# Six masked score blocks summed on VectorE ahead of the products with V

### What is the reference?

```python
o_inter = einsum('bhck,bhkv->bhcv', q_c * exp(b), state)
decay   = exp(where(mask, b[t] - b[s], 0.0)) * mask_f
scores  = einsum('bhtsk,bhsk->bhts', q_c[:, :, :, None, :] * decay, k_c)
o       = o_inter + einsum('bhts,bhsv->bhtv', scores, v_c)
...
return o[:bsz] + flip(o[bsz:])        # forward plus backward
```

### What does the change do?

Part 1 now has the block against the other tile first, and the masks' order follows. `first_sum` adds the four masked blocks of part 0 into one block, which lies behind the three of part 1 (in the first unit, where both parts share a buffer, by two adds, of 256 and 128 columns; elsewhere by one reduction). `second_sum` then reduces the two level blocks of part 1 and that sum to one block in `SUMS`. `weighted` runs once for a head and tile: one product of the other tile's V with the cross block, and one of this tile's V with the sum. Order and semaphores follow.

```diff
--- before.py
+++ after.py
@@ -72,10 +72,13 @@
 
 
 assert len(PAIRS[0]) == 4
-TAKEN = [{0: (), 1: (), 2: (), 3: (0,), 4: (), 5: (4, 1), 6: (5, 2), 7: (6, 3), 8: ()}.get(g, (g - 2,))
-         for g in range(NGROUP)] + [(NGROUP - 2, NGROUP - 1)]
-TAKEN_AT = {g: n + 1 for n, g in enumerate(g for turn in TAKEN for g in turn)}
-SUMS = [PART_OF[:g + 1].count(0) for g in range(NGROUP)]
+
+
+PAIR_OF = [PART_OF[:g].count(PART_OF[g]) for g in range(NGROUP)]
+NPAIR = NGROUP // 2
+FIRST_OF = {g: g - (4 if g < 8 else 1) for g in range(NGROUP) if PART_OF[g] == 1}
+TAKEN = [tuple(x for x in (g - 2,) if x >= 0 and PART_OF[x] == 1) for g in range(NGROUP)]
+TAKEN += [tuple(x for x in (NGROUP - 2, NGROUP - 1) if PART_OF[x] == 1)]
 GROUP0 = [sum(GROUPS_OF[:u]) for u in range(6)]
 
 
@@ -88,7 +91,8 @@
     masks = [same(SUB) * (s <= t) / SUB_SCALE ** 2, same(SUB) * (s >= t) / SUB_SCALE ** 2]
     for m in LEVELS + (CHUNK,):
         masks.append(same(2 * m) * ((s // m) != (t // m)))
-    for n, m in enumerate(masks + [np.ones((P, P))]):
+    masks.insert(4, np.ones((P, P)))
+    for n, m in enumerate(masks):
         c[:, O_MASK + n * P:O_MASK + (n + 1) * P] = m
     c[:, O_ID:O_ID + P] = np.eye(P)
     c[:, O_IOTA:O_IOTA + P] = t
@@ -210,6 +214,7 @@
         SCALE = sb("SCALE", [P, NT, P])
         WARM = sb("WARM", [P, 2])
         HST = sb("HST", [P, 4, 16])
+        SUMS = sb("SUMS", [P, 4, P])
         ZB = sb("ZB", [1, 512], BF16)
         RT = sb("RT", [P, 24, 16])
         IDX = sb("IDX", [P, NT, 8], U32)
@@ -269,6 +274,8 @@
         decayed_ready = sem("decayed_ready")
         score_full = sem("score_full")
         masked = sem("masked")
+        halved = sem("first_scores_halved")
+        first_summed = sem("first_scores_summed")
         summed = sem("summed")
         av_done = sem("av_done")
         osq = sem("head_squares")
@@ -589,19 +596,12 @@
                     last.then_inc(score_full, 1)
 
                 def weighted(g):
-                    (_, _, _, head), t, part = [x for unit in SCORES for x in unit][g]
+                    (_, _, _, head), t, _ = [x for unit in SCORES for x in unit][g]
                     n = L * NGROUP + g
-                    if part:
-                        pe.wait_ge(masked, n + 1)
-                    else:
-                        pe.wait_ge(summed, L * SUMS[-1] + SUMS[g])
-                    sources = [[t, t], [t, t, 1 - t]][part]
-                    o = head_output(head, t)
-                    for c, s in enumerate(sources):
-                        last = mm(o, masked_scores(L, n)[:, c * P:(c + 1) * P], V[:, s, head * P:(head + 1) * P],
-                                  start=(part == 0 and c == 0), stop=(part == 1 and c == 2),
-                                  skip_group_check=True)
-                    last.then_inc(av_done, 1)
+                    pe.wait_ge(summed, L * NPAIR + PAIR_OF[g] + 1)
+                    o, a, dv = head_output(head, t), masked_scores(L, n), slice(head * P, (head + 1) * P)
+                    mm(o, a[:, 0:P], V[:, 1 - t, dv], start=True, stop=False, skip_group_check=True)
+                    mm(o, SUMS[:, n % 4, :], V[:, t, dv], start=False, stop=True, skip_group_check=True).then_inc(av_done, 1)
 
                 g = 0
                 for u in range(6):
@@ -616,9 +616,9 @@
 
                         groups = [[(xb[dims, 1, d, at], xb[dims, 0, d, at]) for d in range(2)] +
                                   [(xb[dims, s, 0, at], xb[dims, s, 1, at]) for s in (2, 3)],
-                                  [(xb[dims, 4, 0, at], xb[dims, 4, 1, at]),
-                                   (xb[dims, 6, 0, at], xb[dims, 5, 1, at]),
-                                   (xb[dims, 7, cross, 0:P], xb[dims, 7, cross, P:2 * P])]]
+                                  [(xb[dims, 7, cross, 0:P], xb[dims, 7, cross, P:2 * P]),
+                                   (xb[dims, 4, 0, at], xb[dims, 4, 1, at]),
+                                   (xb[dims, 6, 0, at], xb[dims, 5, 1, at])]]
                         if i == 1:
                             pe.wait_ge(decayed_ready, 10 * n + 10)
                         scores(g, groups[i])
@@ -915,7 +915,7 @@
 
             def head_squares(L, bank, unit):
 
-                act.wait_ge(av_done, L * NGROUP + GROUP0[unit] + GROUPS_OF[unit])
+                act.wait_ge(av_done, L * NPAIR + (GROUP0[unit] + GROUPS_OF[unit]) // 2)
                 for head in (2 * bank, 2 * bank + 1):
                     for t in range(NT):
                         n = 4 * bank + 2 * t + head % 2
@@ -1418,25 +1418,48 @@
                         dve.wait_ge(masks_in, 16)
                     w = 384 if PART_OF[g] else 512
                     dve.wait_ge(score_full, n + 1)
-                    if g >= 4:
-                        dve.wait_ge(av_done, L * NGROUP + TAKEN_AT[g - 4])
+                    if g >= 4 and PART_OF[g - 4] == 1:
+                        dve.wait_ge(av_done, L * NPAIR + PAIR_OF[g - 4] + 1)
+                    elif g >= 4:
+                        dve.wait_ge(first_summed, L * NPAIR + PAIR_OF[g - 4] + 1)
                     elif L:
-                        dve.wait_ge(av_done, L * NGROUP)
+                        dve.wait_ge(av_done, L * NPAIR)
                     tt(masked_scores(L, n)[:, 0:w], psum[4 + n % 4][:, 0:w], CST[:, O_MASK + PART_OF[g] * 512:][:, 0:w],
                        ALU.mult).then_inc(masked, 1)
 
-                def add_up(g):
+                def add_up(to, source, first, count):
+
+                    blocks = source[:, first * P:(first + count) * P].rearrange("p (m t) -> p t m", m=count)
+                    return nc.vector.tensor_reduce(to, blocks, mybir.AxisListType.X, ALU.add)
+
+                def first_sum(g):
+
+                    n, source = L * NGROUP + g, L * NGROUP + FIRST_OF[g]
+                    dve.wait_ge(masked, source + 1)
+                    if g >= 8:
+                        dve.wait_ge(av_done, L * NPAIR + PAIR_OF[g - 4] + 1)
+                    a = masked_scores(L, source)
+                    if source % 4 == n % 4:
+                        tt(a[:, 0:2 * P], a[:, 0:2 * P], a[:, 2 * P:4 * P], ALU.add).then_inc(halved, 1)
+                        dve.wait_ge(halved, len(PAIRS[0]) * L + PAIR_OF[g] + 1)
+                        tt(a[:, 3 * P:4 * P], a[:, 0:P], a[:, P:2 * P], ALU.add).then_inc(first_summed, 1)
+                    else:
+                        add_up(masked_scores(L, n)[:, 3 * P:4 * P], a, 0, 4).then_inc(first_summed, 1)
+
+                def second_sum(g):
 
                     n = L * NGROUP + g
                     dve.wait_ge(masked, n + 1)
-                    a = masked_scores(L, n)
-                    tt(a[:, 0:256], a[:, 0:256], a[:, 256:512], ALU.add).then_inc(summed, 1)
+                    dve.wait_ge(first_summed, L * NPAIR + PAIR_OF[g] + 1)
+                    add_up(SUMS[:, n % 4, :], masked_scores(L, n), 1, 3).then_inc(summed, 1)
 
                 for u in range(6):
                     for g in range(GROUPS_OF[u]):
+                        if PART_OF[GROUP0[u] + g] == 1:
+                            first_sum(GROUP0[u] + g)
                         mask(GROUP0[u] + g)
-                        if g and PART_OF[GROUP0[u] + g - 1] == 0:
-                            add_up(GROUP0[u] + g - 1)
+                        if PART_OF[GROUP0[u] + g] == 1:
+                            second_sum(GROUP0[u] + g)
                         if u == 0:
                             difference(1 + g // 4, g % 4)
                         elif g < 4 and u < 4:
```

### What did one profiled run look like?

How to read it: one execution, slowest core, us unless ns; L and a number is a source line. 1 busy time by engine, 2 the same in 40 slices (tenths; PEclk the granted TensorE clock), 3 DMA queues, 4 the chain that set the end, 5 groups by cost and what they waited for, 6 DMA issues and landing times.

```text
span 1769.2 us, 24821 instructions
## 1 busy us (share of the span) xinstructions
PE 1674.7 (95%) x9449; PEld 1479.3 (84%) x9449; DVE 1360.8 (77%) x1291; ACT 1078.9 (61%) x1083; POOL 126.3 (7%) x160
## 2 busy tenths in 40 slices
PE   7989799999899788799999999999999999999987
PEld 7978699999899677688888888888888888888877
DVE  5587845444547977698898998998998988988974
ACT  6542543344545335577777777777777777777764
POOL 0036400000000860000000000000000000000000
PEclk9985899999999689799999999999999999999998
DMA  9620145555455004399999999999999999999960
GB/s 325 210 72 1 55 148 181 188 190 167 143 167 167 1 1 164 122 373 363 357 357 342 373 361 343 374 353 347 370 362 349 357 340 380 348 351 371 360 237 24
DMA packets 180916, 446.45 MB, mean 252 GB/s; under 512 B 8044, under 2 KB 82424, under 8 KB 180856
## 3 DMA queue, kind: packets, MB, share of 16 engines
q1 hardware_dynamic: 180856, 445.61, 70.7%
HBM read 444.54 MB, written 1.05 MB: 252 GB/s over the span
## 4 chain that ended last, share of the span: by engine, by line
PE 61%; DVE 4%; ACT 1%; issue 1%; DVEq 0%; ACTq 0%
PE bank L499 18%; PE bank L501 18%; PE bank L500 18%; PE bank L706 2%; PE bank L716 1%; PE bank L601 1%; PE bank L588 1%; PE bank L523 1%; DVE X L1321 1%; DVE X L1425 1%; DVE X L1334 0%; ACT W L866 0%; PE bank L735 0%; PE bank L736 0%; DVE X L1344 0%
## 5 line engine op out<-in xcount | busy, mean ns | idle before, releaser
L1243 DVE TENSOR_TENSOR W<-ring,W 128x2048 fp32r<-128x2048 f32 x421 | 963.4, 2290 | 291.9 <-ACT W L866 290.0
L866 ACT ACTIVATE W<-ring 128x2048 fp32r<-128x2048 f32 x421 | 806.9, 1918 | 372.3 <-PE bank L501 369.8
L499 PE MATMUL bank<-W,VH 128*128 128x512 f32 x896 | 352.8, 394 | 0.5 <-DVE W L1243 0.5
L501 PE MATMUL bank<-W,VL 128*128 128x512 f32 x896 | 350.1, 391 | 0.0
L500 PE MATMUL bank<-W,VH 128*128 128x512 f32 x896 | 349.7, 390 | 0.0
L499 PE MATMUL bank<-W,HH 128*128 128x512 f32 x536 | 211.4, 394 | 4.6 <-DVE HL L1599 4.6
L501 PE MATMUL bank<-W,HL 128*128 128x512 f32 x536 | 209.8, 391 | 0.0
L500 PE MATMUL bank<-W,HH 128*128 128x512 f32 x536 | 209.6, 391 | 0.0
L501 PEld LDWEIGHTS bank<-W,VL 128*128 128x128 f32 x896 | 168.8, 188 | 35.6
L499 PEld LDWEIGHTS bank<-W,VH 128*128 128x128 f32 x896 | 169.0, 189 | 35.2 <-issue 0.9
L500 PEld LDWEIGHTS bank<-W,VH 128*128 128x128 f32 x896 | 169.0, 189 | 34.2
(11 more groups left out here) (233 smaller groups left out, 1940.4 us busy)
## 6 DMA issues: line engine op xcount, KB each, us to landing
ring<-in_w_exp_gate_dram SPq DMA_DIRECT2D x112, 1024.0 KB, 5.6
ring<-in_w_exp_up_dram SPq DMA_DIRECT2D x112, 1024.0 KB, 5.2
ring<-in_w_exp_down_dram SPq DMA_DIRECT2D x112, 1024.0 KB, 5.3
ring<-in_w_in_dram SPq DMA_DIRECT2D x34, 1024.0 KB, 5.7
ring<-in_w_dense_gate_dram SPq DMA_DIRECT2D x11, 1024.0 KB, 5.4
ring<-in_w_dense_up_dram SPq DMA_DIRECT2D x11, 1024.0 KB, 5.3
ring<-in_w_dense_down_dram SPq DMA_DIRECT2D x11, 1024.0 KB, 5.1
ring<-in_w_out_dram SPq DMA_DIRECT2D x8, 1024.0 KB, 5.2
```

The lines of the kernel that those rows point to most:

```text
L499: mm(out, left[0], right[0], start=start, stop=False, skip_group_check=True)
L501: return mm(out, left[1], right[0], start=False, stop=stop, skip_group_check=True)
L866: fn(W[:, n % SPLIT_RING, 0, :], ring[:, n % RING, :], ACT.Copy).then_inc(high_ready, 1)
L1243: tt(W[:, s, 1, :], ring[:, n % RING, :], W[:, s, 0, :].bitcast(F32), ALU.subtract).then_inc(split_ready, 1)
```

### How long did it take before?

| | before |
|---|---|
| median of 3 runs | 1769.52 us (1768.93 to 1770.94) |
| profiled execution, its own time | 1770.84 us |
| profiled execution, span | 1769.2 us |
| TensorE matmul busy | 1674.7 us, 95%, 9449 instructions |
| VectorE busy | 1360.8 us, 77%, 1291 instructions |
| ScalarE busy | 1078.9 us, 61% |
| GpSimd busy | 126.3 us, 7% |

### What happened to the run time?

The kernel needs nearly the same time, 0.14% more.

| | before | after |
|---|---|---|
| median of 20 runs each | 1769.82 us (1767.13 to 1772.57) | 1772.55 us (1771.05 to 1774.50) |
| ratio, 95% interval | | 1.0014 (1.0008 to 1.0021) |
| span of the profiled execution | 1769.2 us | 1772.9 us |
| TensorE matmul busy | 1674.7 us, 9449 instructions | 1652.0 us, 9257 instructions |
| VectorE busy | 1360.8 us, 1291 instructions | 1385.4 us, 1331 instructions |

The kernel is slower by 0.14%, 2.7 us, though TensorE is busy for 22.7 us less. In the profiled executions, which are 3.7 us apart, the two scans together are 3.1 us longer. The tail behind each, from the first gated output to the next `XL`, is 0.4 us shorter (7.39 and 7.00 us in the first scan), which makes it 2.3 us. The other 1.4 us (2.6 us longer ahead of and between the scans, 1.2 us shorter behind) is no more than single executions of one kernel differ by.

What follows compares the result with a forecast made beforehand. TensorE was taken to bound each scan where full at the low clock, VectorE elsewhere: 8.5 us of added VectorE work less 5 us of relief, 3.5 us per layer, 7 us in all, giving 1776 us, range 1767 to 1786.

Steps and rivals of the forecast that it cites:

- the middle case of the forecast: Whole kernel: time within 0.2% of before, chance 0.20, against 0.15 for faster and 0.65 for slower.
- two owners: Each layer's scan, some 80 us: TensorE sets the pace where gapless at clock 0.50, VectorE, full, elsewhere.
- What the relief gives back: TensorE-bound stretches, about three pairs per layer: some 4 us, perhaps 1 us from smaller VectorE waits; 5 us per layer.
- 12 us of added work: VectorE in a scan: 16 times 0.75 us, from two reductions less one add; 8.5 us falls in VectorE-bound stretches.
- priced like a mask of its size: VectorE's new reductions: estimated from masks at 684 ns for 512 elements and 554 ns for 384.
- a clock that stays low for longer: Slow side: less TensorE work could hold 0.50 longer, into the projection behind the scan, for several us more.
- The way to a faster kernel: VectorE's reductions cost around 0.4 us, not lengthened by GpSimd; VectorE grows only 0.4 us a pair, time 1764 us.
- The check from the other side: VectorE in a scan: busy about 67 of 80 us; 16 times 0.75 us makes it 79, unable without start and end waits.

### Why was the prediction nearly right in the outcome and wrong in its terms?

The forecast was 1776 us (1767 to 1786) with slower as the likeliest, and the kernel got slower by 2.7 us, to 1772.55 us. The time lies in the range, but the change is within 0.2%, the middle case of the forecast, and less than half of the 6 us by which 1776 lies above 1769.82. The main cause is shown: in the scans the change takes work from TensorE and gives more of it to VectorE, and VectorE's idle time, 15.7 of 82.3 us in the first scan before, is 3.8 of 83.0 us after. The two halves were timed apart, beside a kernel before of 1770.46 us. TensorE's relief alone, with VectorE's work as before, made the kernel 9.5 us faster (1760.94 us, ratio 0.9948). VectorE's sums, with five products with V still made, made it 6.5 us slower (1776.92 us, ratio 1.0038). Together they give a ratio of 1.0014: once VectorE has the sums, the relief is worth about 4 us instead of 9.5, and once TensorE is relieved the sums cost about 12 us instead of 6.5. That VectorE's instruction time sets the changed scans was tested by making 24 reductions 0.45 us shorter each, with one block left out: the kernel took 1765.20 us, 7.3 of 10.8 us came through, and it was faster than before. The changed order of work came with the sums in each of these runs; what it costs or gives by itself isn't shown.

Point by point:

- **The forecast gave the scan two owners, TensorE where it is full at the low clock and VectorE elsewhere: right.** Where TensorE was full at a granted clock of 0.50, VectorE was busy for 2.86 of 10 us and is now for 9.60 of 10. Between 180 and 190 us it was full before and is full now, with TensorE busy for 4.17 and 4.70 us.
- **What the relief gives back was put at 5 us per scan: right for the relief by itself.** Alone it shortened the two scans by 6.6 and 4.2 us and the kernel by 9.5 us.
- **How much of the sums would fall into VectorE's idle time was put too small.** The forecast let 3.5 of its 12 us of added work vanish there, so that relief and filled gaps made 8.5 us. The masks waited 15.7 us for TensorE in the first scan and wait 2.9 us now, 12.8 us less; the relief alone took only 7.6 us off these waits, and the sums filled the rest.
- **A reduction was priced like a mask of its size, 684 and 554 ns: nearly right for three blocks, wrong for four.** The reduction of three blocks took 593 ns, that of four 1041 ns. Four neighbouring elements are reduced in 686 ns, four at a stride of 128 elements in 1041. This is 12 x 0.36 = 4.3 us per scan that the sum didn't have, and 0.6 us for the 16 of three blocks.
- **The first unit was left out of the sum.** There two adds stand in place of the reduction, and they took 0.73 and 0.65 us, since GpSimd works beside them (0.41 and 0.29 where it doesn't); a reduction at 684 ns was the estimate. This is 4 x 0.70 = 2.8 us per scan. VectorE's added work was therefore 19.0 us in the first scan, and 0.8 us of waits, where the forecast had 12 with its waits.
- **What GpSimd costs VectorE elsewhere was taken as fixed: wrong.** VectorE's products of the diagonal with Q took 1121 ns and its decay differences 663 ns on average before; after, with the same work, 807 and 584 ns, since they met a resting GpSimd more often. That gave 6.2 us back in the first scan and 7.6 us in the second, and hid most of the two terms above. It came with the sums and their order, and not with how long the sums are: with reductions of 590 ns, or with adds, the diagonal's operations inside the scans took at most 0.92 us too, while with the relief alone eight of ten in each scan took 1.21 us.
- **On the slow side the forecast named a clock that stays low for longer: it happened in places and cost little.** The granted clock is 0.50 between 180 and 190 us, where it was 0.94, and 0.53 between 674 and 684 us, where it was 0.85. Yet outside the scans and their tails the profiled executions differ by 1.4 us, which is no more than single executions differ by, and behind the second scan's tail, where the later stretch lies, the changed one is the shorter by 1.2 us.
- **The way to a faster kernel that the forecast named rested on a reduction of about 0.4 us**, which no form with three or four blocks reached (553 ns at least). It named as well that a reduction isn't lengthened by GpSimd; that part was right: the 32 reductions of three blocks took 591 to 595 ns wherever they stood.
- **The check from the other side**, 67 us of VectorE's work and 12 more, came to 79 us, and VectorE is busy for 79.2 us of the first scan. That is luck: 19.0 us came in and 6.2 us went.

So the net per scan was forecast as 12 us of sums, less 8.5 us of waits, 3.5 us. Measured in the first scan it is 19.8 us of sums with their waits, less 12.8 us of masks' waits, less 6.2 us on the untouched operations, 0.8 us; in the second 20.6 less 10.7 less 7.6 us, 2.3 us. Sums that cost too little in the forecast stood against filled waits that were too small and a share of GpSimd's that it didn't have. That they nearly cancelled, and that the time came out within 0.2% of the forecast, is luck.

### What carries over to other kernels?

When work moves from an engine that is full in a part of a stage to one that is full in the rest, price both halves apart, in runs of their own: the gain of the first shrinks (here from 9.5 to about 4 us) as the second loses its gaps. For the engine that gets the work, take the idle time before all its instructions in the whole stage as the budget (15.7 us here, of which 12.8 could be used) and compare it with all that is added (19.0 us), and leave room for operations beside GpSimd, whose price can fall or rise by 0.5 us when their neighbours shift. A reduction over blocks is worth a look at its access pattern first: neighbours or three blocks were cheap, four blocks at a stride weren't, and moving the stride into the writer only moved the cost.

### What did the runs show of the hardware?

- A float32 reduction on VectorE to 128 outputs took 410 ns for two blocks at a stride of 128 elements (512 bytes), 590 to 594 for three and 1032 to 1060 for four, as means of groups; with neighbours 553 ns for three and 686 for four. GpSimd beside it lengthened none: the reductions of four took 1019 to 1071 ns with it and 1037 to 1059 without.
- A mask of 512 elements from PSUM took 0.68 us with a contiguous result and 1.06 to 1.10 us when the result was written at a step of four elements (16 bytes). The Trainium skill, page "SBUF — State Buffer", section "Door 1: The DMA port swizzle (why `[64,N]` ≈ `[32,N]`)", says that SBUF has lines of 16 bytes and that each access which goes to a new line pays. The 1.06 us and more of the write and the 1041 ns of four strided blocks agree with it; the 590 ns of three strided blocks, where every access is on a new line too and the cost over neighbours is 0.04 us, do not.
- VectorE's two-source operation of 512 elements took 0.68 us where GpSimd rested when it started and 1.21 us where GpSimd had started 0.24 us ahead of it, and where it started 10 ns ahead itself GpSimd's took 1.27 us instead of 0.73.
